# The order of weight loads and key loads in the expert-query stage

## What was changed

The load of the weights of tile j + 2 is issued in turn j, in front of the keys of tile j, for those of tiles 4 to 15. Its own wait (the low half of the tile four back is made) stays in `load`. Numbers of loads and bytes are as before.

```diff
+                    t = j + 2
+                    if slots <= t < tiles:
+                        weights.load(sp, t // slots, t % slots)
                     if j >= slots:
                         sp.wait_ge(scored, j - slots + 1)
                     sp.dma_start(keys[:, j % slots, :], keys_t[j, :, :]).then_inc(loaded[j % slots], 16)
-                    if j >= slots:
-                        weights.load(sp, j // slots, j % slots)
```

## The program it belongs to

```python
N_KEYS = 128; PEER_HEADS = 8; PEER_QDIM = 256; PEER_KHALF = 128

def peer_ffn(h, wq, keys, u_tab, v_tab):
    ...
        q = (xb @ wq).reshape(T, PEER_HEADS, 2, PEER_KHALF)
        s = jnp.einsum('thpc,hpnc->thpn', q.astype(jnp.float32), keys.astype(jnp.float32))
        v1, i1 = lax.top_k(s[:, :, 0], PEER_TOPK)
        v2, i2 = lax.top_k(s[:, :, 1], PEER_TOPK)
...
```

## Baseline

| what | us |
|---|---|
| median of 3 runs | 3519.82 |
| lowest, highest | 3517.72, 3521.71 |
| profiled execution, its own time | 3521.28 |
| profiled execution, span | 3519.6 |
| TensorE busy in the span | 3246.2 (92%) |
| VectorE busy | 2359.5 (67%) |
| GpSimd busy | 1102.6 (31%) |

### One profiled run, no edit

How to read it: one execution, slowest core, us unless ns; L and a number is a source line. 1 busy time by engine, 2 the same in 40 slices (tenths; PEclk the granted TensorE clock), 3 DMA queues, 4 the chain that set the end, 5 groups by cost and what they waited for, 6 DMA issues and landing times. The chain is left out here.

```text
span 3519.6 us, 53660 instructions
## 1 busy us (share of the span) xinstructions
PE 3246.2 (92%) x18869; PEld 2867.3 (81%) x18869; DVE 2359.5 (67%) x4054; ACT 975.5 (28%) x1687; POOL 1102.6 (31%) x760
## 2 busy tenths in 40 slices
PE   8879998696999999998999998979998998699989
PEld 6568897575999999998999997847886776478867
DVE  7565665746888888876888887476774435357741
ACT  2322222102333333333333333271221012312200
POOL 4111100341121212213433333304554433245544
PEclk9889999897999999999999999999999999899999
DMA  4000000222778777788999993203332320033323
GB/s 155 18 1 2 1 1 1 75 81 108 233 254 271 244 269 256 247 293 311 366 349 343 352 334 111 60 13 102 95 95 72 92 69 28 23 98 95 95 70 98
DMA packets 214327, 508.81 MB, mean 145 GB/s; under 512 B 18534, under 2 KB 102646, under 8 KB 210588
## 3 DMA queue, kind: packets, MB, share of 16 engines
q1 hardware_dynamic: 155420, 322.15, 27.5%
q0 software_dynamic: 36864, 134.23, 11.6%
q10 hardware_dynamic: 21888, 50.34, 3.7%
HBM read 454.21 MB, written 52.44 MB: 144 GB/s over the span
## 5 line engine op out<-in xcount | busy, mean ns | idle before, releaser
L177 PE MATMUL ev_acc<-ev_w_high,ev_high 128*128 128x384 f32 x1024 | 343.2, 335 | 9.2 <-DVE ev_w_low L2365 9.2
L178 PE MATMUL ev_acc<-ev_w_low,ev_high 128*128 128x384 f32 x1024 | 343.0, 335 | 0.0
L179 PE MATMUL ev_acc<-ev_w_high,ev_low 128*128 128x384 f32 x1024 | 343.0, 335 | 0.0
L2315 POOL DMA_INDIRECT ev_rows<-in_v,ev_list x128 | 182.1, 1423 | 325.5 <-DVE ev_row_sum L2370 312.1
L177 PE MATMUL up_ps<-ffn_high,up_high 128*128 128x512 f32 x704 | 276.7, 393 | 5.8 <-DVEq L650 5.8
L178 PE MATMUL up_ps<-ffn_low,up_high 128*128 128x512 f32 x704 | 275.6, 391 | 0.0
L179 PE MATMUL up_ps<-ffn_high,up_low 128*128 128x512 f32 x704 | 275.4, 391 | 0.0
L172 POOL TENSOR_TENSOR up_low<-normed,up_high 128x1024 fp32r<-128x1024 f32 x88 | 211.4, 2403 | 178.5 <-DVE up_high L167 178.5
L177 PE MATMUL eu_ps<-norm_unit_high,eu_high 128*128 128x384 f32 x768 | 265.4, 346 | 0.0
L179 PE MATMUL eu_ps<-norm_unit_high,eu_low 128*128 128x384 f32 x768 | 257.6, 335 | 0.0
L178 PE MATMUL eu_ps<-norm_unit_low,eu_high 128*128 128x384 f32 x768 | 257.3, 335 | 0.0
(11 more groups left out here) (615 smaller groups left out, 8372.6 us busy)
## 6 DMA issues: line engine op xcount, KB each, us to landing
normed<-in_u SPq DMA_DIRECT2D x128, 512.0 KB, 5.0
mixed<-in_v SPq DMA_DIRECT2D x128, 512.0 KB, 5.7
normed<-in_w_up SPq DMA_DIRECT2D x88, 512.0 KB, 3.5
expert_act<-mixed ACTq DMA_DIRECT2D x128, 192.0 KB, 4.4
expert_gates<-eu_gates ACTq DMA_DIRECT2D x24, 1024.0 KB, 6.9
expert_scores<-expert_gates SPq DMA_DIRECT2D x16, 1536.0 KB, 12.1
ev_act<-expert_act SPq DMA_DIRECT2D x128, 192.0 KB, 5.8
in_w_raw<-in_w_in SPq DMA_DIRECT2D x20, 512.0 KB, 3.6
```

Source lines behind the costliest of these rows:

```text
L177: nc.tensor.matmul(out, w_high.bitcast(F32R), x_high.bitcast(F32R), start=start, stop=False)
L178: nc.tensor.matmul(out, w_high.bitcast(F32R), x_low.bitcast(F32R), start=False, stop=False)
L179: return nc.tensor.matmul(out, w_low.bitcast(F32R), x_high.bitcast(F32R), start=False, stop=stop)
L2315: nc.gpsimd.indirect_dma_start(rows[:, b % 4, :], None, v, bass.IndirectOffsetOnAxis(ap=list_[:, b % 8:b % 8 + 1], axis=0)).then_inc(fetch ...
```

## Timing with the edit

Run time stayed within half a per cent, down by 0.24%.

The changed kernel takes 3507.86 us (median of 14 runs, 3502.98 at the least), the kernel before 3515.72 us (median of 14 runs, the three of the table before among them). The ratio is 0.9976 (95% interval 0.9967 to 0.9984): faster by 0.24%. One of the 14 runs of the changed kernel took 5358.5 us at a granted clock of 0.573, where the others had 0.965 to 0.968; it is not in the ratio, and without it the median is 3507.51 us, 8.21 us under the kernel before.

What follows compares the result with a forecast made beforehand. TensorE was taken to set the stage's tile period, 6.35 us when not waiting; 7.1 us lost over ten tiles plus about 1.2 us for the last two gave 3519.8 - 8.3 = 3511.5 us, range 3507.5 to 3515.5.

Steps and rivals of the forecast that it cites:

- Main cause: Stage's load queue: weights issue behind their tile's keys, which wait for scores of the tile four back; 7.1 us lost.
- The chain and its size: Late load holds VectorE 3.51 us, GpSimd's low half needs 2.36 us, TensorE idles 0.96 us; 7.1 us lost over ten tiles.
- a gain of 8.3 us: Whole stage: 7.1 us from ten tiles plus about 1.2 us from the last two, with nothing absorbing it.
- the predicted 6.35 us: TensorE's period per tile in this stage when not held up: 24 matmuls of products and scores.
- 1.2 us for the last two tiles: End of the stage, outside the ten-tile stretch: about 1.2 us saved, from 1.4 us per long period.
- the eight waits of weight loading, 11.3 us in all: Weight loading's waits in the stage, read as showing the stalls from late loads: eight, 11.3 us.
- No new limit: High and low halves end some 3.5 us after the products two tiles back, against 6.35 us of TensorE work; no stall left.
- The rival, VectorE and GpSimd in each other's way: Without load pacing, the two engines collide; late low halves stall every tile 1.4 us, about 3527 us; slower given 0.03.
- a load needs only the low half of the tile four back: Changed queue: that is a weight load's only need, so it is issued about two tiles earlier and lands long before wanted.
- the level: Whole kernel's starting time, taken as 3519.8 us, from which 8.3 us was subtracted to forecast 3511.5 us.
- the first one: First term of the forecast sum: the time of the kernel before, 3519.8 us.

## Review

### Why the prediction was right in its mechanism and off in its time

**Main cause: right.** In the kernel before, one queue issued the keys of a tile and, behind them, its weights, and the keys waited for scores of four tiles back. The weights needed no such wait. It made them leave so late that from the issue of the keys to the end of casting and subtracting about 7.3 us passed, against 6.35 us of TensorE work per tile. With only this wait taken away (keys in 16 slots, the order of the queue as before) the kernel took 3507.55 us against 3515.8, and the stage 105.49 us instead of 113.82. That is the whole gain of the change, whose stage takes 105.32 us.

**The chain and its size.** Issue to low half, in the kernel before: a weight load issued at 739.26 behind keys at 738.89, its low half ready at 743.76 + 2.36 = 746.12, TensorE starting at 746.17. From the keys to TensorE's start that is 7.28 us. TensorE had 6.35 us of work. The prediction forecast a gain of 8.3 us. Measured: 8.50 us in the stage, about 8.4 us by the ratio (0.24% of 3515.7). The periods after the change are the predicted 6.35 us. Its 1.2 us for the last two tiles was a little small: from the last key load to the end of the stage it was 16.86 us before and 15.48 us after, 1.38 us less. And of the eight waits of weight loading, 11.3 us in all, that it put down to late loads, one of 3.8 us is the start of the first tile and is still there.

**No new limit.** The prediction held that the high and low halves, begun when the products two tiles back end, would be ready in time. They are: the cast begins at 713.15, the low half ends at 714.03 + 2.40 = 716.43 (3.28 us later, where the prediction said some 3.5), and TensorE's next tile, which needs it, begins at 720.04, 3.6 us behind that. The rival, VectorE and GpSimd in each other's way at about 3527 us, did not come. They do meet: VectorE's normalising instruction takes 2.61 us beside the low half, while one of the same kind on as many elements (the low half of the norm, 128 x 512) took 0.75 us at the start of the stage, with GpSimd idle:

```profile
688.16 0.75 DVE L310 SCALAR_TENSOR_TENSOR norm_low<-residual,columns_sb,norm_high 128x512 fp32r<-128x512 f32 x1
```

The Trainium skill, "SBUF — State Buffer", section "Who interferes with whom", says that a VectorE instruction with two SBUF inputs contends with a GpSimd instruction that reads SBUF. The trace agrees: the 2.61 us that begin at 714.36 end at 716.97, 0.54 us after the low half at 716.43. With only the loads of the even tiles moved, the normalising instruction itself shows it: begun at 728.57 beside a GpSimd instruction that ended at 727.63 + 1.57 = 729.20, it took only 1.18 us and ended at 729.75, 0.55 us after it.

```profile
727.63 1.57 POOL L172 TENSOR_TENSOR norm_unit_low<-normed,norm_unit_high 128x512 fp32r<-128x512 f32 x1 [1.19 <-DVE norm_unit_high L167]
...
728.57 1.18 DVE L1576 SCALAR_TENSOR_TENSOR normed<-residual,columns_sb,norm_inv 128x512 f32<-128x512 f32 x1
```

But this blocking was there before the change too (2.56 to 2.62 us), and VectorE's work of 0.69 + 0.68 + 2.61 + 0.43 = 4.4 us per tile still fits into 6.35 us.

**More lead than needed, and another wait than predicted.** The prediction said that with the change a load needs only the low half of the tile four back and leaves about two tiles earlier. The trace shows another wait: the low half of tile 4 is made at 707.68 + 2.40 = 710.08, but the load of tile 8 leaves only at 714.34, behind the keys of tile 5, which waited for the scores of tile 1. That is three tiles earlier than behind the scores of tile 4. So the load still stands behind a wait for scores, one that is met early enough. The lead did not have to be that long. With the weights only put in front of their own tile's wait, one tile earlier, the kernel took 3507.14 us and the stage 105.49 us. The reason is in the numbers: a load is there some 3.7 us after its issue (719.53 to 723.21 in the run with only the even tiles moved, where VectorE was waiting for one), and with one tile of lead VectorE begins 5.2 us after the issue (717.89 to 723.05), because until then the products of the tile two back still use its buffer.

**What the prediction left unsaid: why only every other tile stalled.** All loads were equally late by rule. But the scores that release the next load come before the stall, so a stalled tile gives the next load its stall time as a head start, and that tile is just in time. In the kernel before, the load of tile 9 left at 745.61, before the stalled tile 8 began at 746.17; its low half ended at 750.17 + 2.40 = 752.57, and TensorE began tile 9 at 752.62, 0.86 us after the start of the scores in front of it, where 0.80 is undisturbed. With only the even loads moved, which were those of the stalled tiles, six odd tiles stalled in their place; the stage took 114.46 us and the kernel 3515.38 us, no gain. A forecast that had added up stalls tile by tile for a half change would have been wrong by about 8 us, nearly the whole effect.

**Where it failed: the level.** The predicted time was 3519.8 - 8.3 = 3511.5 us with a range from 3507.5 to 3515.5; measured were 3507.86 us, 3.6 us lower and at the very edge of the range, and the ratio 0.9976 of 3515.72 gives 3507.3 us, just outside it. The term that was mis-sized is the first one. 3519.8 us was the median of three runs (3517.72 to 3521.71), and the same kernel took 3515.72 us as a median of 14 with these three among them (3512.99 to 3521.71), and 3515.8 us as a median of 23 others. That is 4.1 us lower, half of the effect that was forecast. From 3515.72 us the same sum gives 3507.4 us. The range allowed for the size of the gain but hardly for the level, though runs of one kernel differ by 8.7 us. Why these three runs lay high stays open.

### What to carry to other kernels

In a queue that issues in program order, a wait written for one transfer holds every transfer behind it: give each transfer only its own wait, by order or by slots, and check which wait really ends last. Estimate stalls from the period of a tile against its undisturbed period, not by adding up single waits: stalls lend each other head starts, and a change that mends half of the tiles may move them to the other half. For a change worth a quarter of a per cent, forecast the difference, and take the level with the scatter of its few runs.

### What the runs showed that was not expected

A stall costs more than the idle time shown for it. In the kernel before TensorE is shown idle for 0.96 us ahead of the start at 746.17, but that tile's period was 752.84 - 745.24 = 7.60 us, 1.25 us over 6.35. The two timelines of TensorE tell why: with no stall the first product begins 0.80 us after the scores began, inside their 1.05 us, so the shown idle time starts from an end that normally overlaps with the next start. With the stall it begins 2.02 us after them. In the kernel before:

```profile
744.15 1.05 PE L1586 MATMUL wq_scores<-wq_keys,wq_q 128*128 128x128 f32 x8
746.17 0.50 PE L177 MATMUL wq_ps<-norm_high,wq_w_high 128*128 128x512 f32 x1 [0.96 <-POOL wq_w_low L172]
```

After the change:

```profile
712.89 1.05 PE L1588 MATMUL wq_scores<-wq_keys,wq_q 128*128 128x128 f32 x8
713.69 0.48 PE L177 MATMUL wq_ps<-norm_high,wq_w_high 128*128 128x512 f32 x1
```

2.02 - 0.80 = 1.22 us is the cost of the stall, a quarter more than the 0.96 us in brackets. The whole stage shows the same: its 8.50 us are 6.15 us less idle time of TensorE (7.25 before, 1.10 after) and 2.35 us less busy time (106.57 before, 104.22 after) for the same number of matmul records.
